# Attention of a two-layer diffusion backbone: two sections of the conditioning product summed by VectorE over rows in half pieces, one left on TensorE in the first head, and the exponentials scaled by ScalarE

## The chip, the core and the metric

The kernel runs on one core of one Trainium2 chip: TensorE for matrix products, VectorE and ScalarE for elementwise work, GpSimd and SyncE beside them, all with instruction streams of their own that meet through semaphores, and 16 DMA engines. The metric is the device time of one execution in microseconds; the profiled span runs from the first to the last instruction of the core. Everything is fp32.

## What is computed

Two layers over 512 latent tokens of width 1024, with a conditioning vector `c` that gives each layer six vectors (shift, scale and gate for each of two parts). Layer 0 is pooling beside multi-head latent attention, layer 1 a Conformer convolution; each is followed by a mixture of 16 experts, in which each expert picks 64 tokens. Cut to what matters here:

```python
m = silu(c) @ ada_w[l] + ada_b[l]                       # 6 sections of 1024: the "sections" below
sh1, sc1, g1, sh2, sc2, g2 = split(m, 6)
h = rms_norm(x, norm1_g[l]) * (1 + sc1) + sh1
# layer 0: 8 heads, 512 queries, 768 keys (256 of the context, 512 latent)
s = q @ k.T * QK_DIM ** -0.5
p = softmax(s);  o = p @ v
y = concat(pool, attn) @ mix_w_out
x = x + g1 * y
h2 = rms_norm(x, norm2_g[l]) * (1 + sc2) + sh2
x = x + g2 * expert_choice_moe(h2, ...)
```

The 12 sections (6 of each layer) are numbered 0 to 11: 3 is `sh2`, 4 `sc2` and 5 `g2` of layer 0, 6 is `sh1` of layer 1.

## The kernel before, in words

The whole computation is one hand-ordered program. TensorE's stream is the backbone: a list `L0` of products up to the values of attention, then the eight heads, then a list `MIX` (output projection, router), the experts of layer 0, a list `CONV`, and the experts of layer 1. The weights stream through a ring of six slots (`ring`, 2 MB each) in the fixed order `ORDER`; SyncE issues the loads and waits for a slot to come free (`slot_free`) before each, in program order.

**Heads.** A head works on four units `qt` of 128 queries against all 768 keys; `unit = 4 * h + qt`. For a unit TensorE makes the scores (`score`, L1094), VectorE the maximum (L1948) and the bias (L1950), ScalarE the exponential with its row sums (L1496) into one of two tiles `exps[qt % 2]`, VectorE the reciprocal (L1934) and the scaling of the exponentials by it (L1936, `divide`), TensorE the transposition in six parts (`turn`, L797), VectorE the copy of it out of PSUM (`turned`, L1928). When four units are turned, TensorE weighs the values (`weigh`, L1115) and ScalarE copies the output (`output`, L1480). An exponential waits for the turn of two units before, which read the same tile.

TensorE's order in head `h` is: turn of the last head's unit 2; scores 0 and 1; turn of the last head's unit 3; scores 2; weigh the last head; turn of unit 0; scores 3; turn of unit 1; project the queries of the next head (`project_queries`, L1074); in odd heads also the keys of the next two (`project_keys`, L1082 and L1083, copied by ScalarE at L1473). VectorE takes a unit at a time: maximum, bias, `divide` of the unit before, `turned` of the one before that; at the head's end `rotate` (L1922) and the last `divide`. ScalarE has the four exponentials, the output copy, the copy of the next queries, and in odd heads two copies of keys.

**Sections in the heads.** Heads 0 to 2 (`late`, `LATE = 3`) also compute sections 4, 5 and 6 on TensorE: `late_block` (L809, eight products 128x32 by 512 into PSUM bank 7) twice, in front of the scores of units 0 and 2; ScalarE copies the two halves to `ada_rows` (L1486); `late_turn` transposes them in two steps around the scores of unit 3, and VectorE adds up (`section_sum`, L1588) between the steps. Bank 7 also takes the next queries, so `project_queries` waits for the last sum.

**Sections by rows.** Another way is used for section 2 in `L0`, for section 3 behind the heads (`mix_terms`), and for others later: the weights are loaded by rows, and VectorE adds eight terms `w[k] * cond[k]` over 128x1024 (`summed_terms`, L1662 the first, L1665 the rest); TensorE then turns the sum and VectorE reduces over the 128 rows (`section_total`, L1651). The first expert loads wait for the terms of section 3, whose slots they take (`mix_sum`, L596).

Of the kernel before, what the change touches and what calls it, by code (L numbers as in the profile page):

```python
# [17 lines left out]
D = 1024  # L18
N = 512
# [139 lines left out]
def product_and_route(kind):  # L159
# [4 lines left out]
    if kind == "mix":  # L164
        o += conditioning(3)
# [99 lines left out]
def drains(engine, through):  # L265
# [17 lines left out]
         + [("ada", b) for b in range(4, 2 * EARLY)] + [("late", 0), ("late", 1), ("mixout", 0), ("mixout", 1)]  # L283
         + [("none", 0), ("none", 1), ("hole", 0), ("hole", 1)]
# [17 lines left out]
def arrivals(g):  # L302

    turns = {"late": LATE, "mid": len(MIDDLE), "pw1": 2, "none": 0}
    return 16 * sum(turns.get(ORDER[n][0], 1) for n in range(g % SLOTS, g + 1, SLOTS))
# [25 lines left out]
def build(nc, x_in, c_in, ctx_in, cctx_in, ada_w, ada_b, norm1_g, norm2_g, mix_w_in, pool_w, pool_scale,  # L331
# [7 lines left out]
    with stack:  # L339
# [41 lines left out]
        def carver(at):  # L381
# [125 lines left out]
        pool_rows_in, router_in, early_sum, mix_sum, mid_sum, hole_sum = map(  # L507
            sem, ("pool_rows_in", "router_in", "early_sum", "mix_sum", "mid_sum", "hole_sum"))
# [63 lines left out]
        def _(sp):  # L572
# [5 lines left out]
            def slot_free(g):  # L578
# [8 lines left out]
                elif ORDER[before][0] == "late":  # L587
                    sp.wait_ge(late_filled, 2 * LATE)
                elif ORDER[before][0] == "mid":
                    sp.wait_ge(mid_sum, K8 * (len(MIDDLE) - 1) + K8 // 2 * (ORDER[before][1] + 1))  # L590
                elif ORDER[before][0] == "hole":
                    sp.wait_ge(hole_sum, K8 // 2 * (ORDER[before][1] + 1))
                elif ORDER[before] in (("ada", 4), ("ada", 5)):
                    sp.wait_ge(early_sum, K8 // 2 * (ORDER[before][1] - 3))
                elif ORDER[before] in (("ada", 6), ("ada", 7)):
                    sp.wait_ge(mix_sum, K8 // 2 * (ORDER[before][1] - 5))  # L596
                else:
                    sp.wait_ge(filled, last_use(before) + 1)
# [67 lines left out]
            load_rows(GRANULE[("ada", 6)], 3, 0)  # L666
            load_rows(GRANULE[("ada", 7)], 3, 1)
            for b in range(2):
                slot_free(G_LATE + b)
                sp.dma_start(late_slot(b), ada_blocks(0)[EARLY, b, :, :, :]).then_inc(slot_in[(G_LATE + b) % SLOTS], 16)  # L670
# [61 lines left out]

            for i in range(1, LATE):
                l, at = divmod(EARLY + i, SECTIONS // 2)
                for b in range(2):
                    sp.wait_ge(late_filled, 2 * i + b - 1)
                    sp.dma_start(late_slot(b), ada_blocks(l)[at, b, :, :, :])\
                      .then_inc(slot_in[(G_LATE + b) % SLOTS], 16)
# [53 lines left out]
        def _(pe):  # L792
# [86 lines left out]
            def fill(n):  # L879
# [15 lines left out]
                elif kind == "sel":  # L895
# [7 lines left out]
                    elif s in (2, 3):  # L903
                        pe.wait_ge((early_sum, mix_sum)[s - 2], K8)
# [160 lines left out]
            def project_queries(h):  # L1065

                pe.wait_ge(q_staged, h + 1)
                if not isinstance(h, int) or 0 < h <= LATE:
                    pe.wait_ge(section_summed, h)
                elif h > LATE:  # L1070
# [49 lines left out]
            def late_block(h, b):  # L1120

                g = G_LATE + b
                pe.wait_ge(slot_in[g % SLOTS], arrivals(g) - 16 * (LATE - 1) + 16 * h)
                if b == 0:
                    pe.wait_ge(q_nope_done, h + 1)
                    pe.wait_ge(q_rope_done, h + 1)
                else:
                    pe.wait_ge(late_rows, 2 * h + 1)
                ada_block(slot(g).rearrange("p (k n) -> p k n", k=K8), 7).then_inc(late_filled, 1)

            def late_turn(h, half):
                if half:
                    pe.wait_ge(late_summed, h + 1)
                else:
                    pe.wait_ge(late_rows, 2 * h + 2)
                ada_turn(7, half).then_inc(late_turned, 1)

            def head(h, odd, first, more, late):
                if not first:
                    turn(h - 1, 2)  # L1140
                if late:
                    late_block(h, 0)
# [4 lines left out]
                if late:  # L1147
                    late_block(h, 1)
# [13 lines left out]
            def two_heads(j, first=False, more=True):  # L1162
                head(2 * j, 0, first, True, 2 * j < LATE)
                head(2 * j + 1, 1, False, more, 2 * j + 1 < LATE)
# [143 lines left out]
        def _(act_e):  # L1308
# [17 lines left out]
            def drain(n):  # L1326
# [41 lines left out]
                if (kind, args) in (("sel", (2, 1)), ("sel", (MIDDLE[0], 1)), ("sel", (HOLES[1], 1))):  # L1368
                    act_e.wait_ge(drained_v, drains("V", n))
                    save_gate(*{2: (0, 2), MIDDLE[0]: (1, 2), HOLES[1]: (1, 5)}[args[0]])  # L1370
# [113 lines left out]
            def late_rows_out(h, b):  # L1484
                act_e.wait_ge(late_filled, 2 * h + b + 1)
                sc.activation(ada_rows[:, b, :], PS[:, 7, :], ACT.Copy).then_inc(late_rows, 1)  # L1486

            def head(j, odd, first, more, late):
                h = 2 * j + odd
                for qt in range(T):  # L1490
                    if late and qt == 0:
                        late_rows_out(h, 0)
# [5 lines left out]
                    if late and qt == 1:  # L1498
                        late_rows_out(h, 1)
# [5 lines left out]
            def two_heads(j, first=False, more=True):  # L1505
                head(j, 0, first, True, 2 * j < LATE)
                head(j, 1, False, more, 2 * j + 1 < LATE)
# [57 lines left out]
        def _(dve):  # L1565
# [110 lines left out]
            def mix_terms(k0, k1):  # L1676
                if k0 == 0:
                    dve.wait_ge(late_turned, 2 * LATE)
                summed_terms(summed_rows, ("ada", 6), mix_sum, 0, k0, k1)
# [65 lines left out]
            def drain(n):  # L1745
# [10 lines left out]
                elif kind == "sel":  # L1756
# [15 lines left out]
                    elif s == 3:  # L1772
                        fold_router(0)
# [165 lines left out]
            def head(h, first, more, late):  # L1939
                for qt in range(T):  # L1940
                    if late and qt == 3:
                        dve.wait_ge(late_turned, 2 * h + 1)
                        section_sum(h + EARLY, 0, PS[:, 7, :]).then_inc(late_summed, 1)
# [8 lines left out]
                    if late and qt == 3:  # L1952
                        dve.wait_ge(late_turned, 2 * h + 2)
                        section_sum(h + EARLY, 1, PS[:, 7, :]).then_inc(section_summed, 1)
                    if qt:
                        divide(h, qt - 1)
                    if late and qt == 3:
                        dve.wait_ge(section_summed, h + 1)
                        section_bias(h + EARLY).then_inc(late_added, 1)
# [7 lines left out]
            head(0, True, True, True)  # L1967
            with dve.Fori(1, LATE, 1) as h:
                head(h, False, True, True)
            for h in range(LATE, HEADS):  # L1970
                head(h, False, h < HEADS - 1, False)
# [249 lines left out]
```

## Time and profile before

| | us |
|---|---|
| three runs | 1498.03, 1498.6, 1598.49 |
| median | 1498.6 |
| the profiled execution | 1497.9 |
| its span | 1496.1 |
| TensorE busy in the span | 1379.2 |
| VectorE busy | 519.3 |
| ScalarE busy | 223.0 |

The median and the profiled execution agree within 1 us. The page gives busy time by engine, the span in 40 slices, the chain of work that ended last, and the costliest groups of instructions; the answers of the trace give single instructions with their start, their duration and what ended the idle time in front of them. A busy TensorE is not one at its peak, since its instructions are pipelined.

### The profile page before, as it was taken

To read this page: it belongs to the slowest core of one execution; us is meant where nothing else is said; L and a number is where in the kernel's file an instruction comes from. 1 tells how busy PE (TensorE), PEld (TensorE's weight loads), DVE (VectorE), ACT (ScalarE), POOL (GpSimd) and SP (SyncE) were. 2 spreads that over 40 slices of the span, in tenths; PEclk is the share of its full clock that TensorE was granted. 3 is DMA by queue.
4 is the path that set the end of the run, shared out by engine and by line. 5 is a ranking of instruction groups with operands and counts; after the bars stand their busy time and mean duration, and the time that the engine had idled before them with its cause. 6 is when DMAs were issued, how large, how long until landed. Compare 5 with 4: busy or idle time off the path is not lost.

```text
span 1496.1 us, 14367 instructions
## 1 busy us (share of the span) xinstructions
PE 1379.2 (92%) x5653; PEld 564.8 (38%) x5653; DVE 519.3 (35%) x957; ACT 223.0 (15%) x461; POOL 76.9 (5%) x155
## 2 busy tenths in 40 slices
PE   6999999969999988989989999997999999898996
PEld 3545555524333323333324444443433333332322
DVE  3446777550122211122133865654121221120113
ACT  3244331111010100000012121310110010000001
POOL 1010000000000000000000300010000000000001
PEclk9999999989999999999999999998999999999999
DMA  9839305679999999999997326667999999999995
GB/s 367 320 132 334 119 1 192 248 266 381 429 428 428 426 428 427 428 429 426 421 397 293 104 80 225 253 246 276 392 427 430 428 428 428 428 427 429 425 421 206
DMA packets 76987, 500.20 MB, mean 334 GB/s; under 512 B 12872, under 2 KB 13663, under 8 KB 46462
## 3 DMA queue, kind: packets, MB, share of 16 engines
q1 hardware_dynamic: 71134, 486.18, 79.7%
q0 software_dynamic: 2304, 8.39, 1.5%
q10 hardware_dynamic: 3488, 4.76, 0.9%
q8 instruction: 46, 0.75, 0.2%
q14 instruction: 15, 0.12, 0.0%
HBM read 492.99 MB, written 6.31 MB: 334 GB/s over the span
## 4 chain that ended last, share of the span: by engine, by line
PE 59%; DMA 31%; DVE 5%; issue 1%; ACT 1%; POOL 1%; SPq 1%; POOLq 0%; DVEq 0%; ACTq 0%
PE PS L1222 26%; DMA ring<-in_exp_wd_dram 12%; PE PS L1014 6%; DMA ring<-in_exp_wg_dram 5%; DMA arena<-in_exp_wg_dram 4%; DMA ring<-in_exp_wu_dram 4%; PE PS L1254 4%; DMA hT<-in_exp_wu_dram 4%; PE PS L854 4%; PE PS L842 4%; PE PS L797 4%; PE PS L1094 2%; PE PS L935 2%; DMA ring<-in_ada_w_dram 2%; PE PS L1115 1%
## 5 line engine op out<-in xcount | busy, mean ns | idle before, releaser
L1222 PE MATMUL PS<-ring,arena 128*64 128x512 f32 x2144 | 562.9, 601 | 36.1 <-DMA ring<-in_exp_wd_dram 20.0
L1222 PEld LDWEIGHTS PS<-ring,arena 128*64 128x64 f32 x2144 | 179.3, 138 | 356.2 <-issue 326.0
L1222 PE MATMUL PS<-arena 128*64 128x512 f32 x464 | 208.0, 595 | 5.2 <-DMA hT<-in_exp_wg_dram 3.6
L1997 DVE TENSOR_TENSOR x<-x,PS 128x512 f32<-128x512 f32 x128 | 87.8, 686 | 348.4 <-PE PS L1254 348.4
L1254 PE MATMUL PS<-arena 128*128 128x512 f32 x256 | 138.9, 631 | 3.7 <-DVE arena L2030 3.2
L1222 PE MATMUL PS<-hT,arena 128*64 128x512 f32 x288 | 133.1, 612 | 9.1 <-DMA arena<-in_exp_wd_dram 8.2
L1014 PE MATMUL PS<-ring,hT 128*128 128x512 f32 x256 | 114.9, 604 | 0.0
L2030 DVE SCALAR_TENSOR_TENSOR arena<-PS,arena,g_row 128x512 f32<-128x512 f32 x32 | 22.5, 746 | 238.4 <-PE PS L1222 238.4
L1222 PEld LDWEIGHTS PS<-arena 128*64 128x64 f32 x464 | 61.1, 137 | 73.3 <-issue 73.3
L1539 ACT ACTIVATE arena<-PS 128x512 f32<-128x512 f32 x32 | 17.4, 594 | 478.2 <-PE PS L1222 478.2
L1222 PE MATMUL PS<-xn,arena 128*64 128x512 f32 x152 | 73.5, 628 | 2.5 <-DVE arena L2019 1.5
L2015 DVE TENSOR_TENSOR arena<-arena,PS 128x512 f32<-128x512 f32 x32 | 20.6, 685 | 153.6 <-PE PS L1222 153.6
L1014 PEld LDWEIGHTS PS<-ring,hT 128*128 128x128 f32 x256 | 48.4, 193 | 62.7 <-issue 58.7
L1254 PEld LDWEIGHTS PS<-arena 128*128 128x128 f32 x256 | 38.7, 190 | 84.0 <-issue 75.8
L797 PE MATMUL PS<-ident,arena 128*128 128x128 f32 (+4 forms) x393 | 54.1, 276 | 5.9 <-DVE arena L1845 3.4
L842 PE MATMUL PS<-ring,hT 128*128 128x512 f32 x128 | 57.2, 596 | 1.4 <-ACT hT L1480 1.1
L854 PE MATMUL PS<-ring,hT 128*128 128x512 f32 x128 | 57.0, 597 | 1.0 <-ACT hT L1439 1.0
L1222 PEld LDWEIGHTS PS<-hT,arena 128*64 128x64 f32 x288 | 38.8, 140 | 49.9 <-issue 49.9
L797 PEld LDWEIGHTS PS<-ident,arena 128*128 128x128 f32 (+4 forms) x393 | 46.4, 164 | 27.8 <-issue 19.2
L1541 ACT ACTIVATE arena<-PS 128x512 f32<-128x512 f32 x16 | 9.6, 597 | 308.1 <-PE PS L797 308.1
L2136 POOL DMA_INDIRECT xn<-xn_rows,token_at x16 | 15.4, 963 | 607.3 <-PE PS L797 571.5
L797 PE MATMUL PS<-ident,xn 128*128 128x128 f32 x212 | 33.1, 302 | 10.4 <-DVE xn L1571 8.5
(207 smaller groups left out, 1191.4 us busy)
## 6 DMA issues: line engine op xcount, KB each, us to landing
ring<-in_exp_wg_dram SPq DMA_DIRECT2D x46, 2048.0 KB, 29.8
ring<-in_exp_wd_dram SPq DMA_DIRECT2D x46, 2048.0 KB, 26.0
ring<-in_exp_wu_dram SPq DMA_DIRECT2D x42, 2048.0 KB, 24.4
ring<-in_ada_w_dram SPq DMA_DIRECT2D x24, 2048.0 KB, 11.1
arena<-in_exp_wg_dram SPq DMA_DIRECT2D x10, 2048.0 KB, 20.6
hT<-in_exp_wu_dram SPq DMA_DIRECT2D x10, 2048.0 KB, 28.8
arena<-in_exp_wu_dram SPq DMA_DIRECT2D x6, 2048.0 KB, 30.4
xn<-in_exp_wd_dram SPq DMA_DIRECT2D x10, 1024.0 KB, 29.2
```

The lines of the kernel that those rows point to most:

```text
L797: return nc.tensor.transpose(o, i, ident[0:rows, 0:rows])
L842: last = nc.tensor.matmul(PS[:, bank_of(n)[0], :], catT[:, k, t * 128:(t + 1) * 128], w, start=k == 0, stop=k == K8 - 1)
L854: last = nc.tensor.matmul(PS[:, bank_of(n)[0], :], hT[:, k, t * 128:(t + 1) * 128], w, start=k == 0, stop=k == K8 - 1)
L935: last = nc.tensor.matmul(B[:, 0:b - a], h, w, start=i == 0, stop=i == K8 - 1)
L1014: last = nc.tensor.matmul(B, hT[:, k, t * 128:(t + 1) * 128], w[:, k, :], start=k == 0, stop=k == K8 - 1)
L1094: last = nc.tensor.matmul(S[qt % 2][:, a:b], qT[:, qt * 128:(qt + 1) * 128], keys[odd][:, a:b], start=True, stop=True)
L1222: last = nc.tensor.matmul(PS[64 * e:64 * e + 64, bank + half, :], lhs[:, k, 64 * e:64 * e + 64], w[e][:, half * N:(half + 1) * N], start=k ...
L1254: nc.tensor.matmul(PS[:, 6 + i % 2, :], hot[:, (i // 2) * 128:(i // 2 + 1) * 128], y_rows[:, (i % 2) * N:(i % 2 + 1) * N], start=True, sto ...
L1539: sc.activation(act[:, half * N:(half + 1) * N], PS[:, half, :], ACT.Silu).then_inc(silu_done, 1)
L1997: v.tensor_tensor(part, part, PS[:, 6 + i % 2, :], ALU.add).then_inc(scat_added, 1)
L2015: v.tensor_tensor(part, part, PS[:, 2 + half, :], ALU.mult).then_inc(act_done, 1)
L2030: v.scalar_tensor_tensor(y_rows[:, half * N:(half + 1) * N], PS[:, 4 + half, :], gate_col[:, bass.ds(j, 1)], g2_row[:, half * N:(half + 1) ...
```

## The change

Sections 3 and 4 are summed by VectorE over rows inside the heads: section 3 in heads 0 to 2, section 4 in heads 3 to 5, in half pieces of 128x512, one or two at the end of each unit (`unit_pieces`; 16 pieces over 12 units as 1, 1, 2, 1, 1, 2, ...). Section 3's sum is held in `g1_row`, which comes free for it because the gate row is loaded after head 3 and not after head 1. They are turned in heads 3 and 6. Section 6 stays on TensorE, in head 0 alone. Section 5 takes section 3's place behind the heads and in the mix stage. The scaling of the exponentials goes from VectorE (`divide` keeps the reciprocal) to ScalarE (`scale_rows`), behind the exponential of the next unit. The router is folded behind the heads and not behind the last section, VectorE's loop over heads 1 and 2 is written out, and the loads follow the new order.

```diff
-LATE = 3
-HOLES = (EARLY + LATE, SECTIONS - 1)
-MIDDLE = (EARLY + LATE + 1, EARLY + LATE + 2, EARLY + LATE + 3)
+LATE = 6
+IN_HEADS = (3, 4)
+LAST_SUMMED = 5
+TURN_HEADS = (0, 3, 6)
+HOLES = (7, 11)
+MIDDLE = (8, 9, 10)
...
-         + [("ada", b) for b in range(4, 2 * EARLY)] + [("late", 0), ("late", 1), ("mixout", 0), ("mixout", 1)]
-         + [("none", 0), ("none", 1), ("hole", 0), ("hole", 1)]
+         + [("ada", 4), ("ada", 5), ("rows", 0), ("rows", 1), ("late", 0), ("late", 1), ("mixout", 0), ("mixout", 1)]
+         + [("rows", 4), ("rows", 5), ("rows", 2), ("rows", 3)] + [("none", i) for i in range(4)] + [("hole", 0), ("hole", 1)]
...
             for h in range(2):
                 g = G_MIXOUT + h
                 load(g, ...)
+            for b in range(2):
+                load_rows(GRANULE[("rows", 2 + b)], IN_HEADS[1], b)
+            for b in range(2):
+                load_rows(GRANULE[("rows", 4 + b)], LAST_SUMMED, b)
...
+            def late_turn(h, half):
+                i = TURN_HEADS.index(h)
+                if half:
+                    pe.wait_ge(late_summed, i + 1)
+                elif i == 0:
+                    pe.wait_ge(late_rows, 2)
+                else:
+                    pe.wait_ge(q_nope_done, h + 1)
+                    pe.wait_ge(q_rope_done, h + 1)
+                    pe.wait_ge(rows_sum, 2 * K8 * i)
+                ada_turn(7, half, g1_row[:, :] if i == 1 else summed_rows).then_inc(late_turned, 1)
...
+            def scale_rows(h, qt):
+
+                act_e.wait_ge(recip_done, 4 * h + qt + 1)
+                sc.activation(exps[:, qt % 2, :], exps[:, qt % 2, :], ACT.Copy, scale=recips[:, qt:qt + 1])\
+                  .then_inc(exp_scaled, 1)
...
                     sc.activation(exps[:, qt % 2, :], S[qt % 2][:, 0:768], ACT.Exp, bias=biases[:, qt:qt + 1],
                                   scale=SCALE, accum_out=sums[:, qt:qt + 1]).then_inc(exp_done, 1)
-                    if late and qt == 1:
-                        late_rows_out(h, 1)
+                    if qt:
+                        scale_rows(h, qt - 1)
+                    elif not first:
+                        scale_rows(h - 1, T - 1)
+                    if h == 0 and qt == 1:
+                        late_rows_out(1)
                     if qt == 2 and not first:
                         output(*((j, 0) if odd else (j - 1, 1)))
...
-                if j == 0:
+                if j == 1:
+                    act_e.wait_ge(section_summed, 2)
                     load_gate(0, 1)
+            scale_rows(HEADS - 1, T - 1)
             output(HEADS // 2 - 1, 1)
-            act_e.wait_ge(late_added, LATE)
-            save_gate(0, 5)
...
+            def unit_pieces(u):
+
+                i, n = divmod(u, 12)
+                if i >= len(IN_HEADS):
+                    return
+                rows = summed_rows if i else g1_row[:, :]
+                for p in range(16 * n // 12, 16 * (n + 1) // 12):
+                    k, half = divmod(p, 2)
...
+                    w = slot(g)[:, k % 4 * D + half * N:k % 4 * D + (half + 1) * N]
+                    part = rows[:, half * N:(half + 1) * N]
+                    if k == 0:
+                        v.tensor_scalar(part, w, cond[:, k, 0:1], None, ALU.mult).then_inc(rows_sum, 1)
+                    else:
+                        dve.wait_ge(rows_sum, 16 * i + p - 1)
+                        v.scalar_tensor_tensor(part, w, cond[:, k, 0:1], part, ALU.mult, ALU.add).then_inc(rows_sum, 1)
...
                 dve.wait_ge(exp_done, unit + 1)
+                if h:
+                    dve.wait_ge(exp_scaled, unit - 3)
                 v.reciprocal(recips[:, qt:qt + 1], sums[:, qt:qt + 1]).then_inc(recip_done, 1)
-                dve.wait_ge(recip_done, unit + 1)
-                v.tensor_scalar(exps[:, qt % 2, :], exps[:, qt % 2, :], recips[:, qt:qt + 1], None, ALU.mult)\
-                 .then_inc(exp_scaled, 1)
...
                     if qt and not (first and qt < 2):
                         turned(*((h, qt - 2) if qt > 1 else (h - 1, qt + 2)))
+                    unit_pieces(unit)
...
-            dve.wait_ge(late_added, LATE)
+            dve.wait_ge(late_added, len(TURN_HEADS))
             chain(amplitude(0, 1))
+            fold_router(0)
```

## Rows read from the trace of the kernel before

**Rows 1.** The page, chain that ended last: share of the span by engine

```profile
PE 59%; DMA 31%; DVE 5%; issue 1%; ACT 1%; POOL 1%; SPq 1%; POOLq 0%; DVEq 0%; ACTq 0%
```

**Rows 2.** Timeline, TensorE alone: start us, us, engine, line, out<-in, count [idle before <-releaser]

```profile
124.00 2.85 PE L1094 MATMUL PS<-xn,arena 128*128 128x512 f32 x8
...
141.59 1.92 PE L809 MATMUL PS<-ring,cond 128*32 128x512 f32 x16
143.44 2.85 PE L1094 MATMUL PS<-arena 128*128 128x512 f32 x8
...
160.22 2.82 PE L1094 MATMUL PS<-xn,arena 128*128 128x512 f32 x8 [0.43 <-DVE arena L1922]
...
176.35 2.82 PE L1094 MATMUL PS<-arena 128*128 128x512 f32 x8 [1.16 <-ACT xn L1473]
...
190.71 2.82 PE L1094 MATMUL PS<-xn,arena 128*128 128x512 f32 x8
...
206.84 2.82 PE L1094 MATMUL PS<-arena 128*128 128x512 f32 x8 [1.16 <-ACT xn L1473]
...
221.19 2.82 PE L1094 MATMUL PS<-xn,arena 128*128 128x512 f32 x8
...
232.34 3.60 PE L842 MATMUL PS<-ring,hT 128*128 128x512 f32 x8
```

**Rows 3.** Timeline, all engines, head 7 (218 to 275 us)

```profile
222.76 0.96 DVE L1948 TENSOR_REDUCE arena<-PS 128x1 f32<-128x768 f32 x1
...
223.94 0.90 ACT L1496 ACTIVATE arena<-PS,arena 128x768 f32<-128x768 f32 x1 [3.46 <-DVE arena L1950]
...
226.89 2.81 PE L1115 MATMUL PS<-xn,g_row 128*64 128x256 f32 x24 [0.35 <-issue]
...
229.63 0.87 PE L797 MATMUL PS<-ident,arena 128*128 128x128 f32 x6
230.35 1.46 PE L1094 MATMUL PS<-xn,arena 128*128 128x512 f32 x4
230.55 0.96 DVE L1928 COPY xn<-PS 128x768 f32<-128x768 f32 x1 [1.97 <-PE PS L797]
230.61 0.90 ACT L1496 ACTIVATE arena<-PS,arena 128x768 f32<-128x768 f32 x1 [4.38 <-PE PS L797]
```

**Rows 4.** Timeline, all engines, end of head 3: query and key projection, key copy

```profile
171.36 1.88 PE L1074 MATMUL PS<-arena 128*128 128x512 f32 x4
...
173.08 1.02 PE L1082 MATMUL PS<-arena,xn 128*128 128x512 f32 x2
...
174.57 0.80 ACT L1473 ACTIVATE arena<-PS 64x768 f32<-64x768 f32 x1 [0.70 <-PE PS L1083]
```

**Rows 5.** Timeline, SyncE's queue: the DMA issues around attention's end

```profile
148.86 0.92 SPq L605 DMA_DIRECT2D ring<-in_ada_w_dram  x2
242.03 0.34 SPq L681 DMA_DIRECT2D ring<-in_exp_wg_dram  x1
```

**Rows 6.** Single lines: durations in ns (min/median/max), first and last start us, forms

```profile
L1936 DVE TENSOR_SCALAR arena<-arena x32: 619/620/665, 113.1 to 234.7; 128x768 f32<-128x768 f32 x32
L1665 DVE SCALAR_TENSOR_TENSOR ada_rows<-ring,cond,ada_rows x14: 1273/1285/1285, 66.9 to 246.1; 128x1024 f32<-128x1024 f32 x14
L1651 DVE TENSOR_REDUCE cols<-PS x14: 680/692/692, 95.6 to 999.2; 128x4 f32<-128x512 f32 x14
L1377 ACT ACTIVATE hT<-hT,cols,amp x4: 798/806/814, 24.8 to 47.7; 128x512 f32<-128x512 f32 x4
L1385 ACT ACTIVATE arena<-arena,cols,amp x4: 585/586/587, 48.4 to 49.9; 128x256 f32<-128x256 f32 x4
L1513 ACT ACTIVATE xn<-arena x1: 839/839/839, 103.9 to 103.9; 64x768 f32<-64x768 f32 x1
```

**Rows 7.** Busy time by stretch (us and count), then TensorE's granted clock, DMA share, GB/s

```profile
16.00:20.00 4.00, 0.84 (x8) 0.00 (x0) 0.34 (x1) 0.65 (x2) 0.00 (x0) 1.00 1.11 394
306.00:310.00 4.00, 1.88 (x6) 1.23 (x7) 2.34 (x8) 0.58 (x3) 0.00 (x0) 0.50 0.97 401
```

More of the change, by code:

```diff
@@ L302, in arrivals @@
 def arrivals(g):
-    turns = {"late": LATE, "mid": len(MIDDLE), "pw1": 2, "none": 0}
+    turns = {"mid": len(MIDDLE), "pw1": 2, "none": 0}
     return 16 * sum(turns.get(ORDER[n][0], 1) for n in range(g % SLOTS, g + 1, SLOTS))
@@ L587, in slot_free @@
                 elif ORDER[before][0] == "late":
-                    sp.wait_ge(late_filled, 2 * LATE)
+                    sp.wait_ge(late_filled, 2)
+                elif ORDER[before] in (("rows", 4), ("rows", 5)):
+                    sp.wait_ge(mix_sum, K8 // 2 * (ORDER[before][1] - 3))
+                elif ORDER[before][0] == "rows":
+                    sp.wait_ge(rows_sum, K8 * (ORDER[before][1] + 1))
                 elif ORDER[before][0] == "mid":
@@ L665, in _ @@
             load_router(0)
-            load_rows(GRANULE[("ada", 6)], 3, 0)
-            load_rows(GRANULE[("ada", 7)], 3, 1)
             for b in range(2):
-                slot_free(G_LATE + b)
-                sp.dma_start(late_slot(b), ada_blocks(0)[EARLY, b, :, :, :]).then_inc(slot_in[(G_LATE + b) % SLOTS], 16)
+                load_rows(GRANULE[("rows", b)], IN_HEADS[0], b)
+            for b in range(2):
+                load(G_LATE + b, [(late_slot(b), ada_blocks(1)[LATE - SECTIONS // 2, b, :, :, :])])
             def load_granule(l, j, q, dst, arrived):
@@ L742, in _ @@
                           mix_w_out[0, :, h * N:(h + 1) * N].rearrange("(k p) n -> p k n", p=128))])
+            for b in range(2):
+                load_rows(GRANULE[("rows", 2 + b)], IN_HEADS[1], b)
+            for b in range(2):
+                load_rows(GRANULE[("rows", 4 + b)], LAST_SUMMED, b)
             for b in range(2):
@@ L1140, in head @@
                     turn(h - 1, 2)
-                if late:
-                    late_block(h, 0)
+                if h == 0:
+                    late_block(0)
                 score(h, odd, 0)
@@ L1146, in head @@
                     turn(h - 1, 3)
-                if late:
-                    late_block(h, 1)
+                if h == 0:
+                    late_block(1)
                 score(h, odd, 2)
@@ L1162, in two_heads @@
             def two_heads(j, first=False, more=True):
-                head(2 * j, 0, first, True, 2 * j < LATE)
-                head(2 * j + 1, 1, False, more, 2 * j + 1 < LATE)
+                head(2 * j, 0, first, True, 2 * j in TURN_HEADS)
+                head(2 * j + 1, 1, False, more, 2 * j + 1 in TURN_HEADS)
                 if more:
@@ L1482, in output, with late_rows_out, head @@
                 last.then_inc(o_done, 1)
-            def late_rows_out(h, b):
-                act_e.wait_ge(late_filled, 2 * h + b + 1)
+            def late_rows_out(b):
+                act_e.wait_ge(late_filled, b + 1)
                 sc.activation(ada_rows[:, b, :], PS[:, 7, :], ACT.Copy).then_inc(late_rows, 1)
-            def head(j, odd, first, more, late):
+            def scale_rows(h, qt):
+                act_e.wait_ge(recip_done, 4 * h + qt + 1)
+                sc.activation(exps[:, qt % 2, :], exps[:, qt % 2, :], ACT.Copy, scale=recips[:, qt:qt + 1])\
+                  .then_inc(exp_scaled, 1)
+            def head(j, odd, first, more):
                 h = 2 * j + odd
                 for qt in range(T):
-                    if late and qt == 0:
-                        late_rows_out(h, 0)
+                    if h == 0 and qt == 0:
+                        late_rows_out(0)
                     act_e.wait_ge(bias_ready, 4 * h + qt + 1)
@@ L1505, in two_heads @@
             def two_heads(j, first=False, more=True):
-                head(j, 0, first, True, 2 * j < LATE)
-                head(j, 1, False, more, 2 * j + 1 < LATE)
+                head(j, 0, first, True)
+                head(j, 1, False, more)
                 if more:
@@ L1966, in _ @@
             rotate(0)
[L1967 to L1971, printed above, removed]
+            for h in range(HEADS):
+                head(h, h == 0, h < HEADS - 1, h in TURN_HEADS)
             mix_terms(0, 2)
```

75 lines of the change are left out of this document (35 added, 40 removed).

## The prediction

> **What bounds the kernel now.** I read the page first. Its chain of the work that ended last is TensorE and DMA for nine tenths of the span [rows 1]: most of the time is the two expert stages, which the change leaves alone. What is changed lies in attention, eight heads from about 104 to 232 us, and in the mix product behind it. So the question is what attention costs now and whether the rest simply moves with it. In the timeline of TensorE alone the reader is to look at the start of each head's first score products, and at the start of the mix product: 124.0, 143.4, 160.2, 176.4, 190.7, 206.8, 221.2 for heads 1 to 7, then 232.3 [rows 2]. Heads that carry a section ("late") take 19.4 us (head 1) and 16.8 us (head 2); the others of the same kind take 16.1 us (odd, with a key projection) and 14.4 us (even). In all of them TensorE works almost without a gap, so attention is bound by the order of TensorE's instructions. Whatever makes one of them wait is paid in full.
>
> Does the rest move with attention? The first expert load is issued at 242.0 us, behind VectorE's fourth term of the last section [rows 5], and the later ones behind the products and the heads' end. None has a clock of its own. I count a shift of attention once, at full size, to the end.
>
> **The change, part by part.** *Blocks taken off TensorE.* Heads 1 and 2 lose two blocks of eight products each. One block holds the engine from 141.6 to the scores at 143.4, 1.85 us [rows 2], so 3.7 us a head, and their turns go too. Taken by the difference of the heads, the gain is at most 19.4 - 16.1 = 3.3 and 16.8 - 14.4 = 2.4, together 5.7 us: the block in front of head 2's scores also covered the wait for the key copies (1.16 us in head 4 [rows 2]), which comes into sight.
>
> *Row pieces on VectorE.* 32 half pieces of 512 columns come in, one or two behind each of 24 units. A full row costs 1.285 us [rows 6]. A half is bounded by 0.64 (half of it) and 0.76 (a maximum over 768 columns takes 0.96 us and a reduction of 512 0.69, so 512 columns fewer save 0.53 [rows 3, 6]); I take 0.75, the end that allows for a fixed cost, and 0.70 from start to start, since independent neighbours overlap a little. Out go 32 scalings of 0.62 us [rows 6]. A head's VectorE work, four maxima and four copies of 0.95 us, some small ones and five pieces, is about 13 us in a head of 16: not the bound, but each piece stands ahead of the next maximum, and two pieces stand ahead of a reduction or a rotation that TensorE waits for.
>
> *The scaling on ScalarE.* 32 calls of 128x768, SBUF to SBUF, with a pointer scale. Nearest rows: 0.84 us for 64x768 without a pointer, and 0.806 for 128x512 with two pointers, which 256 columns more (0.22, the difference to 128x256) bring to 1.03 [rows 6]. With one pointer it lies between: I take the middle, 0.93. ScalarE has the room: four exponentials of 0.90 and a few copies fill less than half a head. The order is what costs: a scaling of unit u stands behind the exponential of unit u+1, and that exponential waits for the turn of unit u-1 and for its own maximum. Before, VectorE did it at the end of the unit, free of the next exponential across a head's end.
>
> Step by step, with s the start of a head's first scores. Two scores keep TensorE until s+2.66, and the next in its order is the turn of the previous head's fourth unit. Its scaling now stands behind this head's first exponential: maximum s+1.57, exponential s+2.75 (222.76 and 223.94 against 221.19), scaling s+3.64, done s+4.57, seen by TensorE 0.1 later at s+4.67 (the 0.1 is an estimate: the scores at 176.35 follow two copies of 0.8 begun at 174.57 [rows 2, 4]). **Gap A: 2.0 us in each of heads 1 to 7**, where TensorE now starts the turn at once [rows 2, 3]. Then turn 0.70 and score 1.30 (together 1.99, 230.35 to 232.34), weighing 2.74 (226.89 to 229.63): the first unit's turn is at T = s+9.4. The exponential of unit 2, which overwrites the turned tile, starts at T+0.98 (229.63 to 230.61), the scaling of unit 1 behind it at T+1.87, done T+2.80, seen T+2.90; TensorE is free at T+0.70+1.30 = T+2.0. **Gap B: 0.9 us**, in heads without turns (1, 2, 4, 5, 7) [rows 2, 3].
>
> Then the query projection at T+3.6. In an odd head the key projection follows 1.72 later, its copy 1.49 later, and the next scores 1.78 behind that copy's start [rows 2, 4]: next s = T+8.6 = s+18.0. In an even head the third unit's scaling (exponential T+3.88, scaling T+4.77, done T+5.70) opens the turn at T+5.8, 0.5 late, and the next s is T+6.5 = s+15.9; two pieces ahead of the rotation (head 2) make it T+6.9. So a plain pair of heads takes 33.9 us against 30.5 now (176.35 to 206.84).
>
> *The moved turns.* Heads 3 and 6 now turn a summed row. Its reductions read 512 columns (0.69 us [rows 6]) where the old ones read 32. In head 3 the chain on VectorE is copy (T+0.92 [rows 3]), two pieces (to T+3.2), reduction (to 3.9), then TensorE's second turn at T+4.0, the maximum, the second reduction (to 5.7) and the query projection at T+5.8, 2.2 us later than without. In head 6 no pieces stand there: projection T+4.55, 1.72 for it, 0.70 for the next turn and 0.3 (an estimate) for the rotation: next s T+7.3.
>
> *Head 0* keeps its blocks. Pieces ahead of the reduction hold the second turn about 1.0 us, and the scaling of unit 2 its turn 0.4 more; head 1's first block is gone: s1 = 123.3.
>
> *Other moves, costed at nothing:* the router fold, three small operations, goes ahead of the first residual, where VectorE waits for TensorE's last weighing and first products; without that cover it would delay that residual by its own length, at most a reduction of 512 columns (0.69) for each of the three, 2.1 us. The load of the output weights moves ahead of the row loads on SP's queue; the row loads have time, since SP issues nothing between 148.9 and 242.0 us now [rows 5]. The two gate transfers wait on ScalarE's queue for reductions that TensorE's own order already waits for.
>
> *The sum.* s: 123.3; +18.0 = 141.3; +9.4+6.9 = 157.6; head 3, T = 167.0, +5.8+1.72+1.49+1.78 = 177.8; +15.9 = 193.7; +18.0 = 211.7; head 6, T = 221.1, +7.3 = 228.4; head 7: turn at T+2.9, its end 0.7 later, 228.4+9.4+3.6 = 241.4 for the mix product against 232.34. **9.1 us later.** The profiled execution took 1497.9 us (its span is 1496.1, with 1.8 around it), so 1507.0; the median of the runs shown is 0.7 above it.
>
> *A rule against it.* ScalarE's call is longer than VectorE's for the same 768 columns, 0.93 against 0.62 [rows 6]. The Trainium skill (ScalarE: Activation LUTs, section Rules for kernel authors) likewise says to multiply on VectorE and not on ScalarE. By that alone, twelve scalings in sight at 0.31 us each, the change would lose 3.7 us and gain 5.7: it would come out slightly faster. By the rows' order it loses 18.5 us in gaps A and B. I go by the order.
>
> **Rivals.** *Faster, no gaps.* If the scalings never stand in TensorE's way (A under about 0.3 us a head), heads 1 and 2 give back 5.7 us and the turns in heads 3 and 6 take 1.5 each: 1495. For it: ScalarE is idle more than half the time. Against it: program order. Chance 0.09.
> *Partly swallowed.* The gaps come, but the wait for key copies or a later idle time takes some back: 1498 to 1502. For it: after routing, TensorE itself waits; against it: those waits start when the work before them ends. Chance 0.10.
> *The clock falls.* A and the wait for the keys stand 2.7 us apart in heads 2, 4 and 6. TensorE's granted clock was 0.50 (1.2 GHz) in 306 to 310 us, with 1.88 us of work; but with 0.84 us of work, from 16 to 20, it was 1.00 (2.4 GHz) [rows 7]. A fall of four us at half speed behind each of three such places would add 2 us each: 1513; in all heads, 1521. By the Trainium skill (TensorE: Matmul & The Clock Gate, section Part 1: The HAM clock gate) the clock is low by default and recent activity releases it, so that a change which adds idle time can lose it. The two rows point either way; the emptiest four us of attention by my schedule hold about 2 us of work, more than either. Chance 0.08.
> *Larger waits.* Scalings at 1.03, and a second wait for VectorE of 1 to 2 us each in heads 3 and 6: 1510 to 1514. Chance 0.08.
>
> **How the numbers follow.** The forecast, 1503 to 1510 around 1507, has 0.65: twelve gaps by a scaling of 0.84 to 1.03 are -1.1 to +1.2 us, the pieces at 0.64 take 1 us off in heads 2 and 3, and rounding in eight heads some 2 us. The range reaches over "larger waits" and into "partly swallowed": 1500 to 1514. 2% of this kernel is 30 us, about what its measurement can tell from no change; for that attention would have to grow or shrink by a quarter. Within 2%: 0.97; slower 0.02 (clock down through all of attention and more); faster 0.01.
>
> **What would show it.** Right: the turns of row L797 from the exponentials wait for ScalarE about 2 us, seven times, and 0.9 us five times; ScalarE's scalings take about 0.93 us; half pieces 0.75; the mix product starts near 241 us; the first expert load near 250; attention's clock 1.00; everything behind it shifted as a block. Wrong: if the turns do not wait for ScalarE; if the mix product starts before 235 us; if the clock falls in attention; or if the shift at the mix product is not the shift at the end.

## The result, and the profile after

The changed kernel took 1509.4 us (median of five runs, 1505.1 to 1513.2) against 1498.6: a ratio of 1.0076, with a 95% interval of 1.0055 to 1.0097, or 8 to 15 us more. The forecast was 1507.0. One of the runs of before, 1598.49, was slow as a whole and is not in the ratio.

The first view is the same as in [rows 2], TensorE alone, of the kernel after (start us, us, engine, line, out<-in, count, idle before and its releaser). L1096 is `score`, L799 a turn, L1497 the scaling on ScalarE, L1479 the key copy, L1667 `section_total`, L1957 the rotation, L844 the mix product.

```profile
123.80 2.82 PE L1096 MATMUL PS<-xn,arena 128*128 128x512 f32 x8
...
128.41 0.87 PE L799 MATMUL PS<-ident,arena 128*128 128x128 f32 x6 [1.80 <-ACT arena L1497]
...
136.09 0.87 PE L799 MATMUL PS<-ident,arena 128*128 128x128 f32 x6 [0.68 <-ACT arena L1497]
...
141.80 2.82 PE L1096 MATMUL PS<-arena 128*128 128x512 f32 x8 [1.16 <-ACT xn L1479]
...
158.26 2.82 PE L1096 MATMUL PS<-xn,arena 128*128 128x512 f32 x8 [0.45 <-DVE arena L1957]
...
171.57 0.75 PE L799 MATMUL PS<-ident,g_row 128*128 128x128 f32 x4 [1.20 <-DVE cols L1667]
...
178.38 2.82 PE L1096 MATMUL PS<-arena 128*128 128x512 f32 x8 [1.16 <-ACT xn L1479]
...
194.25 2.82 PE L1096 MATMUL PS<-xn,arena 128*128 128x512 f32 x8
...
212.24 2.82 PE L1096 MATMUL PS<-arena 128*128 128x512 f32 x8 [1.16 <-ACT xn L1479]
...
229.22 2.82 PE L1096 MATMUL PS<-xn,arena 128*128 128x512 f32 x8 [0.33 <-DVE arena L1957]
...
242.23 3.60 PE L844 MATMUL PS<-ring,hT 128*128 128x512 f32 x8
```

Read the start of each head's scores and subtract. Heads 1 to 7 take 18.00, 16.46, 20.12, 15.87, 17.99, 16.98 and 13.01 us (the last up to the mix product); the plain pair of heads 4 and 5 takes 33.9, where it took 30.5 [rows 2]. From head 0's first scores (109.87, and 108.99 before) to the mix product attention takes 132.36 us against 123.35: 9.01 more. The mix product itself starts 9.89 later (242.23 against 232.34), since attention begins 0.88 later.

The chain of the work that ended last, as in [rows 1], hardly moves; ScalarE's share rises from 1% to 3%:

```profile
PE 58%; DMA 30%; DVE 5%; ACT 3%; issue 2%; POOL 1%; SPq 0%; POOLq 0%; ACTq 0%; DVEq 0%
```

The new operations: the scaling's row among the groups (busy us, mean ns of one, idle before), and the row of 14 half pieces, those that add up section 4, in the view of their tile, with the columns of [rows 6]:

```profile
L1497 ACT ACTIVATE arena<-arena 128x768 f32<-128x768 f32 x32 | 29.5, 924 | 0.0
```

```profile
L1716 DVE SCALAR_TENSOR_TENSOR ada_rows<-ring,cond,ada_rows x14: 740/743/747, 169.5 to 209.0; 128x512 f32<-128x512 f32 x14
```

What TensorE waits for in attention stands in the view of waits, from 109 to 243 us (engine, line, what it waited for: us in total, times, longest us):

```profile
PE PS L799 <- ACT arena L1497: 16.6, 15, 1.8
PE PS L1096 <- ACT xn L1479: 3.5, 3, 1.2
PE PS L799 <- DVE cols L1667: 1.2, 1, 1.2
PE PS L799 <- DVE cols L1604: 1.0, 1, 1.0
```

Of 16.6 us behind the scaling, 12.6 are seven waits of 1.80 at the heads' fronts (gap A); the other eight share 4.0 (five of 0.68 for gap B and three smaller ones). All engines in head 5 show how gap A comes about:

```profile
196.99 0.90 ACT L1508 ACTIVATE arena<-PS,arena 128x768 f32<-128x768 f32 x1 [3.05 <-DVE arena L1991]
...
197.88 0.92 ACT L1497 ACTIVATE arena<-arena 128x768 f32<-128x768 f32 x1
...
198.86 0.88 PE L799 MATMUL PS<-ident,arena 128*128 128x128 f32 x6 [1.80 <-ACT arena L1497]
```

ScalarE sits idle for 3.05 us, until the new head's first maximum and bias (L1991) let its exponential start; only behind it does it scale the old head's last unit, which TensorE has been waiting for.

### The profile page after: what moved, and what is told of

Read it like the earlier page. It is cut to its first block, busy times and chain, and to the rows that moved or that the text cites. A ratio compares the mean times of both kernels' runs of the same rounds, so it can differ in the third digit from the quotient of the medians.

```text
span 1510.7 us, 14263 instructions
## 1 busy us (share of the span) xinstructions
PE 1377.9 (91%) x5589; PEld 558.7 (37%) x5589; DVE 521.2 (35%) x957; ACT 246.5 (16%) x489; POOL 77.4 (5%) x155
## 4 chain that ended last, share of the span: by engine, by line
PE 58%; DMA 30%; DVE 5%; ACT 3%; issue 2%; POOL 1%; SPq 0%; POOLq 0%; ACTq 0%; DVEq 0%
PE PS L1228 26%; DMA ring<-in_exp_wd_dram 12%; DMA ring<-in_exp_wg_dram 6%; DMA ring<-in_exp_wu_dram 6%; PE PS L1016 6%; PE PS L799 4%; PE PS L1260 4%; PE PS L856 4%; PE PS L844 4%; DMA arena<-in_exp_wg_dram 2%; DMA hT<-in_exp_wu_dram 2%; PE PS L937 2%; PE PS L1096 2%; PE PS L1117 1%; DMA ring<-in_ada_w_dram 1%
## 5 line engine op out<-in xcount | busy, mean ns | idle before, releaser
L1228 PE MATMUL PS<-ring,arena 128*64 128x512 f32 x2144 | 570.6, 609 | 39.7 <-DMA ring<-in_exp_wd_dram 19.9
L799 PE MATMUL PS<-ident,arena 128*128 128x128 f32 (+4 forms) x393 | 54.8, 278 | 22.2 <-ACT arena L1497 16.6
L799 PEld LDWEIGHTS PS<-ident,arena 128*128 128x128 f32 (+4 forms) x393 | 45.8, 164 | 47.7 <-ACT arena L1497 24.7
L844 PE MATMUL PS<-ring,hT 128*128 128x512 f32 x128 | 57.2, 596 | 1.5 <-ACT hT L1486 1.1
L799 PE MATMUL PS<-ident,xn 128*128 128x128 f32 x212 | 34.0, 308 | 12.6 <-DVE xn L1587 8.4
```

What stands on the lines that cost most here:

```text
L799: return nc.tensor.transpose(o, i, ident[0:rows, 0:rows])
L844: last = nc.tensor.matmul(PS[:, bank_of(n)[0], :], catT[:, k, t * 128:(t + 1) * 128], w, start=k == 0, stop=k == K8 - 1)
L1228: last = nc.tensor.matmul(PS[64 * e:64 * e + 64, bank + half, :], lhs[:, k, 64 * e:64 * e + 64], w[e][:, half * N:(half + 1) * N], start=k ...
```

## Experiments

Theory: the loss is the place of the scalings in ScalarE's order, behind an exponential that itself waits. Rivals: the scaling is dear because ScalarE's call is longer than VectorE's; the row pieces crowd VectorE; the clock. The measure beside the time is attention's length from head 0's first scores to the mix product, read from one profiled execution of each kernel; in the two of the changed kernel (after and e7) it agrees to 0.1 us, while the times of one kernel differ by several. Ratios are to the kernel before on the same chip (medians 1499.45 for e1 to e4, 1498.55 for e5 to e8), with 95% intervals.

| run | sections | scaling | attention, us | median us | ratio |
|---|---|---|---|---|---|
| before | blocks in heads 0 to 2 | VectorE | 123.35 | | |
| e4 | as before | ScalarE, behind | 135.34 | 1511.9 | 1.0082 (1.0064 to 1.0099) |
| e8 | as before | ScalarE, in front | 120.70 | 1497.5 | 0.9984 (0.9971 to 0.9997) |
| e3 | row pieces | VectorE | 129.01 | 1504.3 | 1.0035 (1.0022 to 1.0048) |
| after | row pieces | ScalarE, behind | 132.36 | 1509.4 | 1.0076 (1.0055 to 1.0097) |
| e7 | row pieces | ScalarE, behind | 132.46 | 1508.3 | 1.0060 (1.0041 to 1.0079) |
| e1 | row pieces | last unit's in front | 124.55 | 1500.8 | 1.0018 (1.0006 to 1.0030) |
| e2 | row pieces | all in front | 121.98 | 1497.0 | 0.9984 (0.9971 to 0.9996) |
| e5 | pieces of 64 columns | ScalarE, behind | 129.86 | 1504.5 | 1.0040 (1.0027 to 1.0053) |
| e6 | pieces in VectorE's gaps | all in front | 119.60 | 1496.3 | 0.9980 (0.9965 to 0.9995) |

**e4: the scaling alone, behind the exponential.** The kernel before, with nothing but the scaling moved to ScalarE, at the place it has in the changed kernel (VectorE's heads are written out instead of looped).

```diff
+            def scale_rows(h, qt):
+                act_e.wait_ge(recip_done, 4 * h + qt + 1)
+                sc.activation(exps[:, qt % 2, :], exps[:, qt % 2, :], ACT.Copy, scale=recips[:, qt:qt + 1])\
+                  .then_inc(exp_scaled, 1)
...
                     sc.activation(exps[:, qt % 2, :], S[qt % 2][:, 0:768], ACT.Exp, ...
+                    if qt:
+                        scale_rows(h, qt - 1)
+                    elif not first:
+                        scale_rows(h - 1, T - 1)
...
-                v.tensor_scalar(exps[:, qt % 2, :], exps[:, qt % 2, :], recips[:, qt:qt + 1], None, ALU.mult)\
-                 .then_inc(exp_scaled, 1)
```

> The kernel before with one part of the change alone: the scaling moved to ScalarE behind the next unit's exponential (VectorE's loop over heads 1 and 2 is written out so that this can stand in it). All sections stay as before. Theory: seven gaps of 1.8 us and five of 0.7 us come in, some 4.5 us of small waits that TensorE has now go under: about 12 us slower than before, 1509 to 1512. Rival (the row pieces are the loss): within 3 us of before, 1496 to 1501.

Attention grew by 12.0 us and the time by 12.5. Its waits (as above):

```profile
PE PS L797 <- ACT arena L1491: 15.8, 13, 1.8
PE PS L1094 <- ACT xn L1473: 2.3, 2, 1.2
```

The scaling alone makes more than the whole loss; on top of it, the sections' move gives 3.0 us back (132.36 against 135.34).

**e8: the same, in front of the exponential.** e4 with `scale_rows` called before the wait for the next unit's bias.

```diff
+                    if qt:
+                        scale_rows(h, qt - 1)
+                    elif not first:
+                        scale_rows(h - 1, T - 1)
                     act_e.wait_ge(bias_ready, 4 * h + qt + 1)
```

> The kernel before with the scaling on ScalarE, but in front of the next unit's exponential (all sections as before). Theory: none of the 1.8 and 0.68 us gaps comes in; TensorE's own small waits of before stay, and the time is that of before within 2 us, 1497 to 1501: the engine costs nothing, the place costs 12 us. Rival (ScalarE's longer call, 0.92 against 0.62 us, costs by itself): 3 to 4 us slower than before, 1502 to 1504.

Attention is 2.65 us shorter than before, and no wait of TensorE for the scaling is left among its rows:

```profile
PE PS L1094 <- ACT xn L1473: 2.3, 2, 1.2
PE PS L1094 <- ACT arena L1506: 1.6, 5, 0.3
```

Between e4 and e8 nothing differs but the place in ScalarE's order, and attention differs by 14.6 us. So the theory is shown, and the rival of the longer call falls: on ScalarE the scaling is better than on VectorE once it stands in front. Where most of the 2.65 come from is seen in head 5, all engines:

```profile
189.38 2.82 PE L1094 MATMUL PS<-xn,arena 128*128 128x512 f32 x8 [0.67 <-ACT arena L1465]
...
193.30 0.16 DVE L1947 RECIPROCAL arena<-arena 128x1 f32<-128x1 f32 x1
193.40 0.96 DVE L1939 COPY xn<-PS 128x768 f32<-128x768 f32 x1
193.50 0.94 ACT L1491 ACTIVATE arena<-arena 128x768 f32<-128x768 f32 x1 [0.38 <-DVE arena L1947]
...
194.66 1.52 PE L1115 MATMUL PS<-xn,g_row 128*64 128x256 f32 x12
```

VectorE goes straight from the reciprocal to the copy of the turned row, which the weighing needs. The weighing starts 5.28 us behind the head's scores; before it was 5.70 (226.89 against 221.19, in head 7), with a wait of 0.35 in front [rows 2, 3]. That is 0.42 in a head, and the plain heads are shorter by 0.42 (odd) and 0.34 (even).

**e3: the sections alone.** The changed kernel with the scaling back on VectorE.

```diff
-                if h:
-                    dve.wait_ge(exp_scaled, unit - 3)
                 v.reciprocal(recips[:, qt:qt + 1], sums[:, qt:qt + 1]).then_inc(recip_done, 1)
+                dve.wait_ge(recip_done, unit + 1)
+                v.tensor_scalar(exps[:, qt % 2, :], exps[:, qt % 2, :], recips[:, qt:qt + 1], None, ALU.mult)\
+                 .then_inc(exp_scaled, 1)
...
-                    if qt:
-                        scale_rows(h, qt - 1)
-                    elif not first:
-                        scale_rows(h - 1, T - 1)
```

> The changed kernel with the scaling back on VectorE, as before the change; the row pieces, the moved turns and the loads stay. Theory (ScalarE's order): the waits for ScalarE go; VectorE now has about 14.7 us of work a head in heads 0 to 5 and becomes the wait there by 0.5 to 2 us a head: 1496 to 1501, about the time before. Rival (the row pieces are the loss): no faster than the changed kernel, 1508 to 1516, since VectorE has 0.6 us a unit more.

I expected 1496 to 1501 and gave the rival 1508 to 1516; it took 1504.3, between the two, with attention 5.7 us longer than before. Its waits, and in a second block busy time in three stretches (us and count for PE, PEld, DVE, ACT, POOL, then clock, DMA share, GB/s):

```profile
PE PS L1117 <- issue: 4.9, 6, 1.4
...
PE PS L1096 <- DVE arena L1952: 2.6, 4, 1.3
...
PE PS L799 <- DVE cols L1599: 1.8, 1, 1.8
PE PS L799 <- DVE xn L1958: 1.5, 2, 0.7
```

```profile
104.00:238.00 134.00, 114.02 (x575) 68.70 (x576) 108.92 (x200) 49.84 (x96) 14.47 (x46) 0.99 0.36 134
...
116.00:120.00 4.00, 2.18 (x13) 1.30 (x11) 3.93 (x9) 0.99 (x2) 0.00 (x0) 1.00 1.03 400
120.00:124.00 4.00, 4.00 (x13) 2.85 (x14) 3.44 (x8) 0.99 (x2) 0.00 (x0) 0.57 1.02 411
```

VectorE is busy for 108.9 of 134 us; in the same stretch the kernel before (scalings, no pieces) has 94.4, the changed kernel (pieces, no scalings) 91.2 and e8 (neither) 77.7. The rotation (L1952) and the turns now wait for it, and so, it seems, does the weighing (L1117), for which the trace names no releaser ("issue"). The rival of the crowded VectorE holds here: pieces and scalings do not both fit between TensorE's demands. Some 1 us or more of the 5.7 is the clock: behind the wait of 1.82 us for L1599 the granted clock was 0.57 from 120 to 124 us, and a query projection took 2.95 there, where the changed kernel's took 1.96.

**e1 and e2: the gaps taken out of the changed kernel.** e1 moves only the last unit's scaling in front of the next head's first exponential (gap A), e2 every scaling in front of the next unit's (A and B). The diff is e2's; e1 has its last two added lines alone, for `qt == 0`, and keeps the first two that go out.

```diff
                     if h == 0 and qt == 0:
                         late_rows_out(0)
+                    if qt:
+                        scale_rows(h, qt - 1)
+                    elif not first:
+                        scale_rows(h - 1, T - 1)
                     act_e.wait_ge(bias_ready, 4 * h + qt + 1)
...
-                    if qt:
-                        scale_rows(h, qt - 1)
-                    elif not first:
-                        scale_rows(h - 1, T - 1)
```

> The changed kernel with one thing moved: ScalarE scales the previous head's fourth unit in front of the new head's first exponential, not behind it. Theory (the loss is the place of the scalings in ScalarE's order): the seven gaps of 1.8 us at the second turn of heads 1 to 7 go, the 0.68 us gaps stay; the mix product starts 12.6 us earlier than in the changed kernel (near 229.6), the time is about 1497. Rival (VectorE's load by the row pieces sets the heads): the gap moves into a wait for VectorE and the time stays within 3 us of the changed kernel, 1506 to 1512.

> The changed kernel with every scaling placed in front of the next unit's exponential and not behind it; nothing else differs. Theory: the 1.8 us gaps and the 0.68 us gaps both go; a plain even head takes 13.4 us and an odd one 15.1 (33.9 for the pair in the changed kernel, 30.5 before), a wait of about 0.6 us for VectorE's rotation comes up; the mix product starts near 226 and the time is 1491 to 1495, under both kernels. Rival (VectorE's load): 1503 to 1510, with TensorE waiting for VectorE's copies and rotation.

Attention lost 7.8 us in e1 and 10.4 in e2, where I had expected 12.6 and about 16, and the times were 1500.8 and 1497.0, where I had expected about 1497 and 1491 to 1495. The direction is right: e2 gives back the whole loss. The size is not, and the waits of e1 and of e2 say why; the first two are e1's:

```profile
PE PS L799 <- ACT arena L1497: 4.0, 8, 0.7
...
PE PS L1096 <- ACT arena L1510: 2.2, 7, 0.3
```

```profile
PE PS L1096 <- ACT arena L1512: 2.2, 7, 0.3
PE PS L1096 <- DVE arena L1957: 2.0, 3, 1.4
PE PS L1117 <- issue: 1.8, 3, 0.8
PE PS L799 <- DVE cols L1667: 1.2, 1, 1.2
...
PE PS L1096 <- ACT arena L1471: 0.7, 1, 0.7
```

Gap A had covered other waits. Without it the third scores wait for the exponential that empties their PSUM tile, 0.32 us in each of seven heads (2.2 in all), and the weighing waits in three heads, 1.8 us in all; with B gone too, the rotation in front of head 3 (1.38 at 155.37, 0.45 in the changed kernel) and the copy of the next queries (L1471, 0.7) come into sight. The two long ones of the weighing's waits are the pieces' doing. Head 5 of e2, all engines:

```profile
188.52 2.82 PE L1096 MATMUL PS<-xn,arena 128*128 128x512 f32 x8 [0.67 <-ACT arena L1471]
...
191.15 1.40 DVE L1716 SCALAR_TENSOR_TENSOR ada_rows<-ring,cond,ada_rows 128x512 f32<-128x512 f32 x2
...
193.63 0.96 DVE L1963 COPY xn<-PS 128x768 f32<-128x768 f32 x1
...
194.69 2.81 PE L1117 MATMUL PS<-xn,g_row 128*64 128x256 f32 x24 [0.82 <-issue]
```

Two pieces stand ahead of the second maximum and of the copy, which starts 5.11 us behind the scores; in the same head of e8, without pieces, it is 4.02. The trace names no releaser ("issue"); that it is the copy follows from its end (194.59) and the weighing's start (194.69).

**e5: the pieces' length.** Every piece reads 64 columns in place of 512, so that sections 3 and 4 are not computed.

```diff
-                    w = slot(g)[:, k % 4 * D + half * N:k % 4 * D + (half + 1) * N]
-                    part = rows[:, half * N:(half + 1) * N]
+                    w = slot(g)[:, k % 4 * D + half * N:k % 4 * D + half * N + 64]
+                    part = rows[:, half * N:half * N + 64]
```

> The changed kernel with every row piece cut from 512 to 64 columns (the rest of each sum is left out, so sections 3 and 4 are not computed); all instructions, waits, loads and turns stay. It measures what the pieces' length costs. Theory (ScalarE's order sets the heads, the pieces only four places): the waits of TensorE for VectorE's reductions in heads 0 and 3 (1.0, 1.2 and 0.3 us) and for the rotation ahead of head 3 (0.45) go or shrink; the gaps of 1.8 and 0.68 us stay; about 3 us less than the changed kernel, 1505 to 1508. Rival (VectorE's load): 8 us or more less, 1498 to 1501.

Attention came down by 2.5 us to 129.9, and the time, 1504.5, is just under what the theory had (1505 to 1508) and well above the rival's 1498 to 1501. A piece now takes 0.28 us in place of 0.74:

```profile
L1716 DVE SCALAR_TENSOR_TENSOR ada_rows<-ring,cond,ada_rows x14: 273/276/280, 166.3 to 204.4; 128x64 f32<-128x64 f32 x14
```

TensorE's waits for the scaling are what they were (16.6 us, 15 times, 1.8 the longest). So in the changed kernel this cut of the pieces, by five eighths of their time, is worth some 2.5 us, and 6.5 of the 9.0 stay: gaps A and B do not come from VectorE's load.

**e6: pieces where VectorE is idle.** e2, with the pieces of each unit given by hand: in heads 1 to 5 three or four in unit 2, where they now stand ahead of the copy of the turned row, while VectorE waits for the turn, and none in the unit 3 behind it.

```diff
-                for p in range(16 * n // 12, 16 * (n + 1) // 12):
+                counts = ((1, 1, 1, 1, 1, 1, 4, 0, 1, 1, 4, 0), (1, 1, 3, 0, 1, 1, 3, 0, 1, 1, 4, 0))[i]
+                for p in range(sum(counts[:n]), sum(counts[:n + 1])):
...
+                    if qt == 2:
+                        unit_pieces(unit)
                     if qt and not (first and qt < 2):
                         turned(*((h, qt - 2) if qt > 1 else (h - 1, qt + 2)))
-                    unit_pieces(unit)
+                    if qt != 2:
+                        unit_pieces(unit)
```

> The scaling in front of the next exponential as in the second run, and the pieces of heads 1 to 5 moved to where VectorE waits for TensorE: one each behind units 0 and 1, three or four of unit 2 in front of the copy of the first turn, none behind unit 3. Theory: in the second run TensorE still waited for VectorE 1.38 us at the rotation ahead of head 3, 1.20 and 0.34 at head 3's reductions, and 0.8 at the weighing in heads 2 and 5; most of these go: the heads take 3 to 4 us less than there, 1492 to 1494. Rival (VectorE has no idle time that counts, the order of the pieces is indifferent): 1496 to 1499.

Attention is 2.4 us shorter than in e2, where I expected 3 to 4, and the time 1496.3 where I expected 1492 to 1494. The weighing's wait fell from 1.8 to 0.5, but a new one came:

```profile
PE PS L1096 <- ACT xn L1479: 3.5, 3, 1.2
PE PS L1096 <- ACT arena L1512: 2.2, 7, 0.3
PE PS L799 <- DVE xn L1964: 2.0, 3, 0.7
PE PS L1076 <- DVE cols L1667: 1.3, 2, 0.7
...
PE PS L1117 <- issue: 0.5, 3, 0.2
```

In three heads (1, 2 and 5, those with four pieces in unit 2) the pieces are longer than VectorE's idle time, and the next turn waits 0.7 us for the copy of the turned row (L1964) behind them. e6, e2 and e8 are each a little faster than the kernel before, by 0.2% with intervals that end short of 1; which of the three is fastest these intervals do not tell.

**e7: the changed kernel again**, unaltered, for what repeats.

> The changed kernel unaltered, beside the others on the same chip. Both theories: 1506 to 1511, 0.5 to 1.0% above the kernel before.

Attention repeats (132.46), and the part behind the mix product does not. The largest single difference lies in the first products of layer 0's experts; after's two rows first, then e7's two, each time the products' row of TensorE's timeline and then the busy time by stretch (columns as under e3):

```profile
341.08 10.50 PE L1228 MATMUL PS<-ring,arena 128*64 128x512 f32 x33 [1.65 <-DVE arena L2029]
```

```profile
340.00:348.00 8.00, 6.92 (x20) 2.27 (x22) 0.43 (x2) 2.26 (x4) 0.65 (x1) 0.57 0.79 312
```

```profile
341.75 7.48 PE L1228 MATMUL PS<-ring,arena 128*64 128x512 f32 x33 [1.64 <-DVE arena L2029]
```

```profile
340.00:348.00 8.00, 6.36 (x31) 2.65 (x32) 1.10 (x4) 2.79 (x5) 0.94 (x1) 1.00 1.00 353
```

The same 33 products take 10.50 us at a granted clock of 0.57 and 7.48 at 1.00. From the mix product's start to the end of the span it is 1263.8 us before, 1268.5 after, 1263.4 in e7 and 1270.0 in e8: that part varies from run to run, whatever the kernel.

## Why the prediction was right

**The heads, one by one.** Forecast for heads 1 to 7: 18.0, 16.3, 20.2, 15.9, 18.0, 16.7 and 13.0; measured 18.00, 16.46, 20.12, 15.87, 17.99, 16.98, 13.01. Attention was to grow by 9.1 and grew by 9.0. That the sums meet so closely is in part luck. Head 0 was to take 14.3 us (from 109.0 to 123.3) and took 13.93: the pieces were to hold the second turn about 1.0, but it waits 1.03 where it had waited 0.50 before, and unit 2's turn waits 0.17 where 0.4 was forecast. Heads 2 and 6 were 0.2 and 0.3 longer than forecast, and these errors cancel. The scaling took 0.924 us (0.93 forecast). By the Trainium skill (ScalarE: Activation LUTs, section What ACT_TABLE_LOAD costs) an activation takes 186 ns and 0.833 ns an element, and 93 ns more for a pointer operand, which makes an estimate of 919 ns for 768 columns. The trace, with 924, agrees. A half piece took 0.743 (0.75), and two in a row 1.40, as forecast. The first expert load was issued at 251.9 us (near 250; 242.0 before [rows 5]).

**Gaps A and B** measured 1.80 and 0.68 where 2.0 and 0.9 were forecast, yet the turns start where they should: 128.41 is s + 4.61 (4.67 forecast), and 136.09 is T + 2.84, with T = 133.25 (2.90). What was off is where the idle time begins, as the records have it: TensorE's work ends about 0.2 us later than the sums of starts put it. A gap read from starts and a gap printed in a row are not the same number; only the starts add up to a head.

**The term that was mis-sized** is "By the rows' order it loses 18.5 us in gaps A and B", as a price of the gaps. They are there, 16.6 us by the view of waits, but without them the kernel gains 10.4 (e2), since about 6 us of them lie over waits that are there anyway (2.2 of the third scores, 1.8 of the weighing, 1.2 more of the rotation, 0.7 of a projection's copy). The prediction had TensorE work "almost without a gap" before, yet the view of waits of that kernel (109 to 243 us) lists 8.6 us of waits, among them

```profile
PE PS L1115 <- issue: 1.7, 5, 0.3
PE PS L1094 <- ACT arena L1496: 1.6, 5, 0.3
```

The total came out because the schedule was followed head by head and not summed over gaps. The same holds for the 5.7 us of the blocks: the sections' move is worth 3.0 us with the scaling behind the exponential (e4 to after), costs 1.3 with it in front (e8 to e2), gains 1.1 with the pieces in the idle time (e8 to e6), and costs 5.7 with the scaling on VectorE (before to e3, the clock's 1 us or more included). It has no price of its own.

**Rivals.** "Faster, no gaps" falls with seven waits of 1.8. With the gaps out, in e2, attention gains 1.4 us, where that rival had 2.7; the waits listed under e2 take the difference. "Larger waits": head 3's second wait is there (1.20 for the reduction), but inside the forecast; head 6 has one of 0.65. "Partly swallowed": the shift of 9.0 over attention comes back as 10.8 in the medians (9.8 in e7's). Over e1 to e8 attention's shift and the time's agree within 1.7 us: +1.2 and +1.4, -1.4 and -2.5, +5.7 and +4.9, +12.0 and +12.5, +6.5 and +6.0, -3.8 and -2.3, +9.1 and +9.8, -2.7 and -1.1. Beyond that, nothing behind attention swallows or multiplies it. "The clock falls": not in the changed kernel's attention, where it was 1.00 throughout with 14.4 of 18.0 us busy in head 1; it did in e3, so the rival was not an idle one.

**The profiled execution** is 14.6 us longer than the one before, not 9. In it 0.9 came ahead of attention (clock 0.72 from 16 to 24 us, a block of 3.6 instead of 1.9 us), 9.0 in attention, and the rest behind it, 3.0 of that in the row of 10.50 us shown under e7. By that execution alone one of the prediction's signs of being wrong is there: the shift at the mix product (9.9) is not the shift at the end (14.6). Since e7 does not have these 3.0, they are not the change's, and its medians put the end at 9.8; what sets the clock from run to run at that place stays open.

**The rule against the change** did not decide. The Trainium skill (ScalarE: Activation LUTs, section Rules for kernel authors) says to multiply on VectorE and not on ScalarE. ScalarE's call is longer here too, 0.924 against 0.620 us [rows 6], but e8 with it is 2.65 us shorter in attention than the kernel before with VectorE's, and e4 12.0 longer.

## What to carry to other kernels

When work moves to an engine with room to spare, ask first what stands ahead of it in that engine's program order, and what that waits for: here the same 32 instructions on the same engine were worth +12.0 or -2.7 us by standing behind or in front of one instruction. Put a result that another engine is already waiting for in front of an instruction that itself waits. And price a change by walking the schedule start by start; gaps summed from a view of waits promise more than their removal gives, since one wait lies over another.

## What the runs showed of the hardware beyond that

The granted clock differed between two executions of one program at the same place (0.57 and 1.00, 3.0 us apart), and fell inside attention in e3 behind one wait of 1.82 us, while seven waits of 1.80 us in the changed kernel left it at 1.00. The work in front does not tell them apart: TensorE was busy for 2.18 us in the four us up to the end of that wait in e3 (116 to 120), and for 2.20 or 2.21 in the four us up to the end of each of the seven. No run here tells what decides between the two.
